# First gather of an expert block: one quarter ahead of the first piece, one behind each of three pieces

**Profiler page.** One profiled execution on the slowest core, in us unless ns is written; L12 is line 12 of the kernel. 1 busy time (PEld: TensorE's weight loads), 2 busy tenths in 40 slices (PEclk: granted clock), 3 DMA queues, 4 the chain that ended last, 5 costly groups with the idle time before them and its releaser, 6 DMA issues.

```text
span 1286.9 us, 19351 instructions
## 1 busy us (share of the span) xinstructions
PE 1071.0 (83%) x8232; PEld 623.0 (48%) x8232; DVE 449.7 (35%) x936; ACT 252.3 (20%) x370; POOL 248.4 (19%) x82
## 2 busy tenths in 40 slices
PE   8999999998899779996889666766699967897663
PEld 5999999887534334532424222422245324242222
DVE  6698985314521312043332222111220311122225
ACT  3434468534211000100101000100001001010002
POOL 6787877883200000000000000000000000000001
PEclk9999999999899989998999988987899988999778
DMA  7665654787499999999999999999999999999996
GB/s 228 196 174 163 190 162 166 281 319 315 153 414 409 420 421 421 422 420 421 420 422 419 422 420 421 421 420 421 421 420 416 414 421 420 421 420 420 421 418 254
DMA packets 100598, 461.65 MB, mean 359 GB/s; under 512 B 6969, under 2 KB 40153, under 8 KB 51353
## 3 DMA queue, kind: packets, MB, share of 16 engines
q1 hardware_dynamic: 99616, 459.30, 89.3%
q0 software_dynamic: 384, 0.84, 0.5%
q10 hardware_dynamic: 507, 0.21, 0.1%
HBM read 458.22 MB, written 2.10 MB: 358 GB/s over the span
## 4 chain that ended last, share of the span: by engine, by line
PE 43%; SPq 25%; DMA 24%; DVE 4%; issue 2%; ACT 1%; DVEq 0%; ACTq 0%
PE psum L1452 43%; DMA ring<-in_exp_w_down 17%; SPq L476 15%; SPq L481 9%; DMA ring<-in_exp_w_up 6%; DMA rows<-in_x 1%; DVE region L1286 0%; SPq L508 0%; DVE rows L962 0%; DVE square_store L1085 0%; DVE act_lo L967 0%; ACT turned L842 0%; DVE rows L954 0%; PE psum L1641 0%; DVE stats L933 0%
## 5 line engine op out<-in xcount | busy, mean ns | idle before, releaser
L1452 PE MATMUL psum<-ring,turned 128*32 128x256 f32 (+2 forms) x3584 | 367.4, 462 | 104.8 <-DMA ring<-in_exp_w_up 98.5
L1286 DVE TENSOR_TENSOR region<-region,psum 128x512 f32<-128x512 f32 x248 | 154.8, 682 | 528.6 <-PE psum L1452 528.6
L1452 PEld LDWEIGHTS psum<-ring,turned 128*32 128x32 f32 (+2 forms) x3584 | 150.3, 126 | 324.1 <-DMA ring<-in_exp_w_up 155.9
L608 POOL TENSOR_TENSOR w_lo<-w_raw,w_hi 128x2048 fp32r<-128x2048 f32 x48 | 223.1, 4653 | 56.3 <-ACT w_hi L666 56.3
L1452 PE MATMUL psum<-ring,rows 128*32 128x512 f32 (+3 forms) x1120 | 180.0, 623 | 52.3 <-DMA ring<-in_exp_w_down 46.0
L626 POOL TENSOR_TENSOR region<-region,ring 128x512 f32<-128x512 f32 x2 | 2.5, 1272 | 937.7 <-ACT region L909 937.7
L1452 PEld LDWEIGHTS psum<-ring,rows 128*32 128x32 f32 (+2 forms) x1120 | 50.5, 124 | 144.4 <-issue 81.5
L666 ACT CAST w_hi<-w_raw 128x2048 fp32r<-128x2048 f32 x48 | 91.6, 1908 | 123.1 <-PE psum L1452 105.8
L1452 PE MATMUL psum<-rows,turned 32*128 32x512 f32 (+3 forms) x560 | 103.5, 625 | 1.5 <-ACT rows L873 1.5
L1452 PEld LDWEIGHTS psum<-turned,scaling 128*128 128x128 f32 x704 | 86.1, 199 | 31.9 <-issue 23.0
L1452 PE MATMUL psum<-turned,scaling 128*128 128x128 f32 x704 | 93.2, 288 | 6.4 <-ACT turned L842 4.7
(11 more groups left out here) (227 smaller groups left out, 639.9 us busy)
## 6 DMA issues: line engine op xcount, KB each, us to landing
ring<-in_exp_w_gate SPq DMA_DIRECT2D x128, 1024.0 KB, 25.0
ring<-in_exp_w_up SPq DMA_DIRECT2D x128, 1024.0 KB, 26.9
ring<-in_exp_w_down SPq DMA_DIRECT2D x128, 1024.0 KB, 26.1
w_raw<-in_w_in SPq DMA_DIRECT2D x16, 2048.0 KB, 9.4
w_raw<-in_w_out SPq DMA_DIRECT2D x8, 2048.0 KB, 8.1
rows<-in_x SPq DMA_DIRECT2D x2, 1024.0 KB, 6.4
ring<-in_ln_g SPq DMA_DIRECT2D x1, 1024.0 KB, 11.6
ring<-in_ln_b SPq DMA_DIRECT2D x1, 1024.0 KB, 13.8
```

The costliest lines, as they stand in the source:

```text
L608: nc.gpsimd.tensor_tensor(split_part(w_lo, j), raw_part(j), split_part(w_hi, j), ALU.subtract).then_inc(w_lo_ready, 1)
L1286: V.tensor_tensor(dst, dst, psum[:, 4 + i, :], ALU.add).then_inc(added, 1)
L1452: return nc.tensor.matmul(dst, lhs, rhs, start=first, stop=last)
```

**Timings so far.**

- time, median of 3 runs: 1286.47 us (1286.47 to 1288.94)
- profiled execution, its own time: 1288.76 us
- its span in the profile: 1286.9 us
- TensorE (PE) busy: 1071.0 us, 83%
- VectorE (DVE) busy: 449.7 us, 35%
- ScalarE (ACT) busy: 252.3 us, 20%
- GpSimd (POOL) busy: 248.4 us, 19%
- moved by DMA: 461.65 MB, mean 359 GB/s
- DMA rate from slice 12 of 40 (about 354 us) to slice 39: 409 to 422 GB/s
- chain that ended last: PE 43%, load queue (SPq) 25%, DMA 24%

**Computes.**

```python
def hier_moe(x, wg, bg, we, be, w_gate, w_up, w_down):
    # w_full[b,t,g,e]: weight of each token for each expert
    # (top 1 of 4 groups, then top 2 of 8 experts), zero for most
    ...
    y = jnp.zeros_like(x)
    for g in range(N_GROUPS):
        h = jax.nn.silu(jnp.einsum("btd,edf->btef", x, w_gate[g])) * jnp.einsum("btd,edf->btef", x, w_up[g])
        y = y + jnp.einsum("btef,efd->btd", h * w_full[:, :, g, :, None], w_down[g])
    return y
```

**Modification.** Only the first unit's gather is placed otherwise. One quarter is gathered ahead of piece 0, and one behind each of the pieces 0, 1 and 2.

```diff
                 if x == 0:
                     gather(0, 0)
-                    gather(0, 1)
                 elif lane == 0:
 
                     pe.wait_ge(xg_copied, (u + 1) * QUARTERS)
@@
                         pe.wait_ge(xg_copied, q + 1)
                     gate_up(s, q, lane, slots, gu_out(x, slots)).then_inc(piece_used, 1)
-                    if x == 0 and q < 2:
-                        gather(0, q + 2)
+                    if x == 0 and q < 3:
+                        gather(0, q + 1)
                     if x == 0 and q == 1:
                         turn_place(0)
```

**After the run.** The kernel needs nearly the same time, 0.36% more.

| | before | after |
|---|---|---|
| time, median of 7 runs each | 1286.47 us (1286.36 to 1288.94) | 1291.88 us (1289.61 to 1294.36) |
| ratio | | 1.0036, 95% interval 1.0026 to 1.0046 |
| profiled execution, its own time | 1288.76 us | 1291.69 us |
| its span | 1286.9 us | 1289.9 us |
| TensorE busy | 1071.0 us, 83% | 1062.0 us, 82% |

The ratio is worth 3.3 to 5.9 us, 4.6 us at its middle; the two medians alone lie 5.4 us apart. The two spans differ by 3.0 us.

The account below looks back on a forecast made before the run. The prediction took TensorE, not the loads, to set the time in this stretch: four waits of 0.64 + 0.68 + 0.32 + 0.95 = 2.6 us pass on to the end, giving 1289.3 us, range 1286.6 to 1292.5.

Parts of the forecast that it names:

- That the kernel gets slower, near 1289.3 us: Whole kernel: 1289.3 us, range 1286.6 to 1292.5; chances slower 0.53, within 0.2% 0.42, faster 0.05.
- The four waits, 2.6 us in sum: First expert's pieces 0 to 3: TensorE stands for ScalarE's copies, 0.64 + 0.68 + 0.32 + 0.95 = 2.6 us.
- about 0.05 us each way: Between TensorE and ScalarE around each quarter's copy: hand-over time, beside 0.59 us for the copy itself.
- the turn of the placing matrix: Ahead of piece 2: TensorE's turn of about 0.36 us fills half the wait, leaving 0.32 us.
- The earlier first loads bring nothing: First freed slots: piece 0 starts 1.54 us sooner, but the earlier loads don't keep this gain.
- The delay is passed on in full: Behind piece 3, freed about 2.6 us later: the later TensorE chain shifts every load behind it.
- the last hard wait of the load queue: Load queue near 396.02 us, long behind piece 3: its last hard wait for a slot.
- one unbroken stream to the end: Loads behind the last hard wait near 396.02 us: they run without a break to the kernel's end.
- The clock: Pause at 333.31 us: may hold back the rise from 1.2 GHz; piece 0 at half speed costs 2 to 3.5 us more.

**Why the prediction was right, and where its sum was not.**

The kernel got slower by 0.36%, or 4.6 us (ratio 1.0036, interval 1.0026 to 1.0046; the medians are 1286.47 and 1291.88 us). The main cause is that TensorE now stands four times for ScalarE, three times for the copy of the quarter that it has just gathered and once for the copy of the placing matrix queued behind one: 0.77 + 0.77 + 0.55 + 0.95 = 3.04 us, where it stood for none before, at a place where its work sets when the weight loads can go on. These waits are shown in the trace; the 1.6 us by which the time grew beyond them are not explained for certain. Where three of the four waits were taken away again, by gathering two quarters behind piece 0 and one behind piece 1, the kernel was at 0.9998 of the time before (0.9984 to 1.0012).

**That the kernel gets slower, near 1289.3 us.** Right in direction, and "slower" was the outcome given the largest chance, 0.53. The measured median of 1291.88 us is 2.6 us above the forecast and inside its range of 1286.6 to 1292.5 us, but by 0.6 us only. The forecast is also 0.2 us more than 1286.47 us and the sum of 2.6 us give.

**The four waits, 2.6 us in sum.** The prediction put one wait ahead of each of the four gate and up pieces of the first expert, for 0.64, 0.68, 0.32 and 0.95 us. All four were there, with the longest ahead of piece 3, behind the copy of the placing matrix. The sum was 0.4 us too small, and the term that was mis-sized is the hand-over of "about 0.05 us each way". From TensorE to ScalarE it is 0.04 us. From the copy to the first matmul of a piece it is 0.15 us: the copy ends at 333.55, the piece's weight load starts at 333.67 and its first matmul at 333.70. So each wait is 0.04 + 0.58 + 0.15 = 0.77 us and not 0.64 or 0.68. Ahead of piece 2 the turn of the placing matrix filled 0.22 us of it and not 0.36. The last wait was taken as 0.95 us and is 0.95 us; there the hand-over back is 0.05 us, from the end of the placing matrix's copy at 353.04 to the turn at 353.09. With the copy of the placing matrix put ahead of the fourth quarter's copy, the stretch from the first copy to the end of piece 3 went from 24.19 to 23.63 us, so this order alone is worth 0.56 us.

**The earlier first loads bring nothing.** Right. The first freed slot was loaded 1.80 us sooner (1.46 us counted from the first copy), and the loads then ran dry at 359 GB/s between 355 and 373 us, against 409 before. The other way about, with all four quarters ahead of piece 0, the first load started 3.9 us later than in the kernel before (3.3 us counted from the first copy), and the time stayed (1.0002, 0.9991 to 1.0014).

**The delay is passed on in full.** Right up to the end of TensorE's chain: 2.66 us at the silu that ScalarE starts behind piece 3, 2.64 us at the load that the queue starts near 396 us and 2.64 us near 427 us. In the traces of all the kernels run, with delays ahead of piece 3 from none to 5.5 us, the load near 396 starts 41.50 to 41.52 us behind the silu. With 5.5 us of work added to TensorE ahead of piece 3 the time rose by 4.3 us (2.4 to 6.1), which agrees but doesn't show the last part. The prediction's reason was partly misread: it called the load near 396 the last hard wait of the load queue, but in the kernel before the queue stood for TensorE ten more times between 396.5 and 427 us, for 19.3 us in all. The chain goes from TensorE to the load queue at 427.00, 31 us later, so more of the kernel hangs on TensorE than was said, and the conclusion stands. That the loads are "one unbroken stream to the end" was too strong. The fetch rate dips once more, near 1000 us, to 400 GB/s before and 388 GB/s after in the slice from 1000 to 1010 us; and the distance from the silu to the end of the span varied between 931.5 and 933.2 us in the traces of all these kernels but one, with no order by kernel. The one is that with added work, 936.7 us: its clock was at 0.71 between 1258 and 1275 us, where the kernel before had 1.00. Its own time, 1297.47 us, is the highest of that kernel's ten runs (median 1293.45 us), so this looks like spread from run to run and no part of the change.

**The clock.** The prediction named the new pause as a risk of 2 to 3.5 us, outside its sum. It came true in 2 of 4 traces of the changed kernel, where piece 0 took 5.41 and 5.54 us instead of 3.65, at a granted clock of 0.50 (1.2 GHz) until 338 and 336.7 us; in the other two the clock was at 1.00 by the start of piece 0. The cost at the end of piece 3 is 1.8 to 1.9 us where it happens, less than named. From the first copy to the silu behind piece 3 the kernel takes 4.0 us longer in the mean of these four traces, and the times say 4.6 to 5.3 us. With two spare matmuls in the place of the first pause, the kernel was at 1.0024 (3.1 us; interval to 1.0035) beside 1.0041 for the changed one (from 1.0027), and in its one trace the clock had risen ahead of the place of the pause. This is the best candidate for the 1.6 us that the four waits don't explain, and so for the time above the forecast, but three things keep it open. Where the clock was still at 0.50 when the first quarter ended, the rise came 4.4 and 4.6 us later in two traces with the pause but 0.3 us later in a third, against 0.3 to 1.2 us in four without it; chance is not ruled out by so few. To the end of the span the traces with a late rise are only 0.7 us longer than those with an early one. And the kernel with the placing matrix's copy put first has the same pause, yet its time is only 1.5 us (-0.1 to 3.2) above the kernel before. The Trainium skill, page "TensorE: Matmul & The Clock Gate", section "What's actually happening", says that how many matmuls run at the slow clock differs from run to run for one kernel. The traces agree: with unchanged code the slow part ended within the first quarter in one trace, and only in piece 0 in two others.

**What to carry to other kernels.**

Where an engine makes something, another copies it and the first then uses it, put other work of the first engine in between: here 2 us of gather hid a round trip of 0.77 us at no cost, and without it every step paid for it. Count the round trip from the engine's last row to its next one, with both hand-overs, and look at what the copying engine has in its queue ahead of the copy that is needed. Freeing the first buffer earlier was worth nothing here, as the buffers behind it were freed later. Ask which of the releases that the load queue waits for comes last ahead of its unbroken stretch.

**What the runs showed of the hardware.**

- The hand-over between engines is not one figure in the rows: 0.04 us from TensorE's last matmul to ScalarE's copy; from a copy's end 0.12 us to the weight load and 0.15 us to the first matmul of a piece, but 0.05 us to the turn of the placing matrix. A round trip for a 128x512 float32 quarter with nothing in between is 0.77 us in every trace, at either clock.
- In three executions the clock was still at 0.50 when a pause of 0.77 us began behind 3.8 us of work. It rose 4.4 us after the start of the pause in one, 4.6 us in another, and within the pause, after 0.3 us, in the third. The later pauses of 0.55 to 0.95 us, taken at 1.00, did not lower the granted clock: it was 1.00 from 338 to 355 us in the first trace after the change.
- A quarter of the gather takes 1.79 us between other quarters, and 2.05 us by its row, 1.98 us to the next start, where a piece follows.
